# Low parts of the feed-forward weights: made by ScalarE and an adding transfer instead of by VectorE

**Profiler page.** How to read it: one execution, slowest core, us unless ns; L and a number is a source line. 1 busy time by engine, 2 the same in 40 slices (tenths; PEclk the granted TensorE clock), 3 DMA queues, 4 the chain that set the end, 5 groups by cost and what they waited for, 6 DMA issues and landing times.

```text
span 1598.8 us, 31456 instructions
## 1 busy us (share of the span) xinstructions
PE 1561.7 (98%) x12506; PEld 1526.9 (96%) x12506; DVE 1009.9 (63%) x1644; ACT 721.5 (45%) x1321; POOL 322.7 (20%) x742
## 2 busy tenths in 40 slices
PE   8999899988999999999999999999999999999999
PEld 8999787868999999999999999999999999999999
DVE  3346788874887445535567787868873455355684
ACT  4445677863444324314334537744443333144352
POOL 4702344420154012102210000002530121022000
PEclk9999999998999999999999999999999999999999
DMA  7746000053222222222232222242222222222322
GB/s 271 146 103 225 1 1 1 18 180 98 78 82 91 93 80 93 86 100 80 84 106 87 80 80 80 92 135 67 92 81 93 88 86 93 82 91 93 104 67 96
DMA packets 42635, 148.01 MB, mean 93 GB/s; under 512 B 6432, under 2 KB 8752, under 8 KB 42176
## 3 DMA queue, kind: packets, MB, share of 16 engines
q1 hardware_dynamic: 36864, 125.58, 24.4%
q0 software_dynamic: 5632, 20.48, 3.7%
HBM read 140.57 MB, written 9.10 MB: 94 GB/s over the span
## 4 chain that ended last, share of the span: by engine, by line
PE 87%; DVE 7%; ACT 3%; issue 2%; DMA 0%; POOL 0%; ACTq 0%; DVEq 0%
PE PS L2098 77%; PE PS L2262 2%; PE PS L2149 1%; PE PS L2150 1%; PE PS L2224 1%; ACT ARENA L867 1%; DVE SMALL L1399 1%; PE PS L2397 1%; DVE LO L491 1%; DVE PTSL L1239 1%; PE PS L2215 1%; DVE X L1705 1%; PE PS L2216 1%; DVE ARENA L1788 0%; ACT HI L485 0%
## 5 line engine op out<-in xcount | busy, mean ns | idle before, releaser
L2098 PE MATMUL PS<-XH,HI 128*128 128x272 f32 (+1 forms) x1936 | 406.5, 291 | 9.4 <-DVE XL L1239 8.6
L2098 PE MATMUL PS<-XH,LO 128*128 128x272 f32 (+1 forms) x1936 | 402.9, 289 | 0.0
L2098 PE MATMUL PS<-XL,HI 128*128 128x272 f32 (+1 forms) x1936 | 402.3, 288 | 0.0
L485 ACT ACTIVATE HI<-RAW 128x1024 fp32r<-128x1024 f32 x223 | 235.3, 1057 | 255.1 <-PE PS L2098 227.9
L491 DVE TENSOR_TENSOR LO<-RAW,HI 128x1024 fp32r<-128x1024 f32 x223 | 274.4, 1231 | 104.0 <-ACT HI L485 94.4
L2098 PEld LDWEIGHTS PS<-XH,HI 128*128 128x128 f32 x1936 | 306.9, 189 | 11.0 <-DVE LO L491 8.7
L2098 PE MATMUL PS<-GH,HI 128*128 128x272 f32 (+1 forms) x1504 | 313.7, 290 | 0.9 <-DVE LO L491 0.6
L2098 PE MATMUL PS<-GH,LO 128*128 128x272 f32 (+1 forms) x1504 | 311.1, 288 | 0.0
L2098 PE MATMUL PS<-GL,HI 128*128 128x272 f32 (+1 forms) x1504 | 310.5, 288 | 0.0
L2098 PEld LDWEIGHTS PS<-XL,HI 128*128 128x128 f32 x1936 | 305.9, 189 | 0.1
L2098 PEld LDWEIGHTS PS<-XH,LO 128*128 128x128 f32 x1936 | 304.7, 189 | 0.0
(11 more groups left out here) (384 smaller groups left out, 1900.1 us busy)
## 6 DMA issues: line engine op xcount, KB each, us to landing
RAW<-in_w_stream SPq DMA_DIRECT2D x223, 512.0 KB, 3.3
ARENA<-in_cache_cmp POOLq DMA_DIRECT2D x32, 128.0 KB, 3.2
out_win_old<-in_win_copy POOLq DMA_DIRECT2D x1, 4064.0 KB, 17.3
X<-in_x SPq DMA_DIRECT2D x4, 544.0 KB, 7.4
X<-in_x POOLq DMA_DIRECT2D x1, 2176.0 KB, 8.4
ARENA<-in_cache_sel POOLq DMA_DIRECT2D x16, 128.0 KB, 2.9
ARENA<-in_cache_win POOLq DMA_DIRECT2D x4, 512.0 KB, 5.3
SEL<-in_cache_sel SPq DMA_DIRECT2D x16, 128.0 KB, 2.0
```

Of the source, the lines that this page charges most:

```text
L485: nc.scalar.activation(HI[:, s * CH:(s + 1) * CH], RAW[:, (c % RAWS) * CH:(c % RAWS + 1) * CH], ACT.Copy).then_inc(hi_ready, 1)
L2098: ins = mm(PS[0:rows, b + h, 0:width], w[:, 0:rows], cols(part, h), start=first and len(parts) == 2 and n == 0, stop=last and len(parts) == 1)
```

**Timings so far.**

- time, median of 3 runs (lowest, highest): 1600.86 us (1600.57, 1601.2)
- span of the profiled execution: 1598.8 us
- TensorE matmuls busy: 1561.7 us, 98%
- VectorE busy: 1009.9 us, 63%
- ScalarE busy: 721.5 us, 45%
- GpSimd busy: 322.7 us, 20%
- DMA: 148.01 MB, mean 93 GB/s
- high parts, line 485: 223 x 1057 ns on ScalarE
- low parts, line 491: 223 x 1231 ns on VectorE

**Computes.**

```python
def conv_ffn(x, prev, w_up, conv_w, conv_b, w_down):      # w_up 1024 x 6144, w_down 3072 x 1024
    u, state = causal_dwconv(x @ w_up, conv_w, conv_b, prev)   # 3 taps along the tokens
    return (jax.nn.gelu(u[..., :D_FF]) * u[..., D_FF:]) @ w_down, state

def layer_tail(x, mix, ffn_prev, p, ...):
    h = layer_norm(ALPHA * x + mix, ln_mg, ln_mb)
    f, ffn_state = conv_ffn(h, ffn_prev, w_up, conv_w, conv_b, w_down)
    h = layer_norm(ALPHA * h + f, ln_fg, ln_fb)
    return h + jax.nn.sigmoid(h @ w_gate) * (p @ w_proj), ffn_state
```

**Modification.** For the 144 chunks of the two feed-forward layers VectorE makes no low part. ScalarE reads RAW twice: once into HI, once with a scale of -1 into LO. A transfer issued by GpSimd then adds the chunk of weights, read from device memory once more, to LO. TensorE waits for that transfer, and RAW is free for the next load once the negative is written. GpSimd issues these transfers between its taps, in the first third ahead of the tap of the same tile, in the others behind it. The other 79 chunks are split as before. The loops of SyncE and the waits on computed counts are written out with constants.

```diff
+IN_FFN = [any(C0[f"ffn{i}"] <= c < C0[f"proj{i}"] for i in (0, 1)) for c in range(N_CHUNKS)]
+def count(flags, c):
+    return sum(1 for x in flags[:c + 1] if x)
...
         def split_hi(act, c, t=None):
             s = c % SLOTS
-            act.wait_ge(raw_landed[c % RAWS], dyn(16 * (c // RAWS + 1), t, 16 * 24 // RAWS))
+            at, raw = slice(s * CH, (s + 1) * CH), RAW[:, (c % RAWS) * CH:(c % RAWS + 1) * CH]
+            act.wait_ge(raw_landed[c % RAWS], 16 * (c // RAWS + 1))
             if c >= SLOTS:
-                act.wait_ge(tile_done, dyn(LAST_USER[c - SLOTS] + 1, t, 24))
-            nc.scalar.activation(HI[:, s * CH:(s + 1) * CH], RAW[:, (c % RAWS) * CH:(c % RAWS + 1) * CH],
-                                 ACT.Copy).then_inc(hi_ready, 1)
+                act.wait_ge(tile_done, LAST_USER[c - SLOTS] + 1)
+            nc.scalar.activation(HI[:, at], raw, ACT.Copy).then_inc(hi_ready, 1)
+            if IN_FFN[c]:
+                nc.scalar.activation(LO[:, at], raw, ACT.Copy, scale=-1.0).then_inc(minus_hi, 1)
 
         def split_lo(dve, c, t=None):
+            if IN_FFN[c]:
+                return
             s = c % SLOTS
...
+        def add_weights(pool, c, t=None):
+            if not IN_FFN[c]:
+                return
+            s = c % SLOTS
+            pool.wait_ge(minus_hi, count(IN_FFN, c))
+            pool.dma_start(LO[:, s * CH:(s + 1) * CH], a["w_stream"][c * P:(c + 1) * P, :], accum_op=ALU.add)\
+                .then_inc(lo_landed[s], 16)
+
+        def weights_ready(eng, c):
+            if IN_FFN[c]:
+                eng.wait_ge(lo_landed[c % SLOTS], 16 * count(IN_FFN[c % SLOTS::SLOTS], c // SLOTS))
+            else:
+                eng.wait_ge(lo_ready, c + 1 - count(IN_FFN, c))
+
+        def raw_free(eng, c):
+            if IN_FFN[c]:
+                eng.wait_ge(minus_hi, count(IN_FFN, c))
+            else:
+                eng.wait_ge(lo_ready, c + 1 - count(IN_FFN, c))
...
+            for c in range(RAWS, N_CHUNKS):
+                raw_free(sp, c - RAWS)
...
+            lows = Splits(pool, add_weights)
...
+                lows.after(base - 1)
                 for t in range(3):
                     for n in range(16):
+                        if t == 0:
+                            lows.after(base + n)
...
                             .then_inc(tap0_done, 1)
+                        lows.after(base + 24 * t + n)
+                    for n in range(16, 24):
+                        lows.after(base + 24 * t + n)
...
             def chunk_ready(c, t=None):
-                pe.wait_ge(lo_ready, dyn(c + 1, t, 24))
+                weights_ready(pe, c)
```

More of the change, by code:

```diff
@@ L255, in build @@
         hi_ready, lo_ready = sem("hi_ready"), sem("lo_ready")
+        minus_hi = sem("minus_hi")
+        lo_landed = [sem(f"lo_landed{i}") for i in range(SLOTS)]
         tile_done = sem("tile_done")
@@ L481, in split_hi @@
             s = c % SLOTS
-            act.wait_ge(raw_landed[c % RAWS], dyn(16 * (c // RAWS + 1), t, 16 * 24 // RAWS))
+            at, raw = slice(s * CH, (s + 1) * CH), RAW[:, (c % RAWS) * CH:(c % RAWS + 1) * CH]
+            act.wait_ge(raw_landed[c % RAWS], 16 * (c // RAWS + 1))
             if c >= SLOTS:
-                act.wait_ge(tile_done, dyn(LAST_USER[c - SLOTS] + 1, t, 24))
-            nc.scalar.activation(HI[:, s * CH:(s + 1) * CH], RAW[:, (c % RAWS) * CH:(c % RAWS + 1) * CH],
-                                 ACT.Copy).then_inc(hi_ready, 1)
+                act.wait_ge(tile_done, LAST_USER[c - SLOTS] + 1)
+            nc.scalar.activation(HI[:, at], raw, ACT.Copy).then_inc(hi_ready, 1)
+            if IN_FFN[c]:
+                nc.scalar.activation(LO[:, at], raw, ACT.Copy, scale=-1.0).then_inc(minus_hi, 1)
         def split_lo(dve, c, t=None):
+            if IN_FFN[c]:
+                return
             s = c % SLOTS
-            dve.wait_ge(hi_ready, dyn(c + 1, t, 24))
+            dve.wait_ge(hi_ready, c + 1)
             nc.vector.tensor_tensor(LO[:, s * CH:(s + 1) * CH], RAW[:, (c % RAWS) * CH:(c % RAWS + 1) * CH],
                                     HI[:, s * CH:(s + 1) * CH].bitcast(F32), ALU.subtract).then_inc(lo_ready, 1)
+        def add_weights(pool, c, t=None):
[15 more added lines that the diff above has]
+                eng.wait_ge(lo_ready, c + 1 - count(IN_FFN, c))
         class Splits:
@@ L543, in _ @@
                         sp.dma_start(CACHE1[1][:, bb * 1024:(bb + 1) * 1024], a["cache_win"][4 + bb]).then_inc(win_landed, 16)
[L544 to L548, removed]
                 load(c, c % RAWS)
@@ L666, in tail @@
             def tail(layer, ph):
-                base_a = taken(O0[f"ffn{layer}"])[1] - 1
+                base, base_a = O0[f"ffn{layer}"], taken(O0[f"ffn{layer}"])[1] - 1
                 at_phase(pool, ph)
```

**Effect.** Run time went up by 1.7%.

| | before | after |
|---|---|---|
| time, median of 4 runs (lowest, highest) | 1601.03 us (1600.57, 1602.89) | 1627.55 us (1626.05, 1632.49) |
| span of the profiled execution | 1598.8 us | 1625.4 us |
| VectorE busy | 1009.9 us | 842.5 us |
| ScalarE busy | 721.5 us | 856.6 us |
| GpSimd busy | 322.7 us | 454.2 us |

The change makes the kernel slower by 1.7% (ratio 1.0171, 95% interval 1.0155 to 1.0186), about 26.6 us.

What follows compares the result with a forecast made beforehand. The prediction took TensorE to bound the feed-forward body, with nothing won there. Two layer entries add 8 to 12 us and surrounding stages may give back 1 us: 1611 us forecast, range 1602 to 1645.

Steps and rivals of the forecast that it cites:

- VectorE's work was off the path, nothing to be won in the body: Feed-forward body, 461 to 829 us: TensorE is busy for all 368.00 us, so removing VectorE low parts gains nothing.
- The entries cost 4 to 6 us each: Entry of each feed-forward layer: the new chain lands 4.2 us late, or 6 with a 7 us transfer; two layers 8 to 12.
- the forecast 457.6: Layer entry: start of the high part that began at 458.19 before, predicted to move only to about 457.6 us.
- the end of a tile at about 454.8: Layer entry: the fourth tile's end, claimed to hold back the start although three VectorE subtractions of 1.2 us go.
- the forecast 465.0 to 466.7: Layer entry: chunk landing, 457.6 + 2.1 + 5.3 = 465.0 us with a plain-length transfer, later with an adding one of 7 us.
- The body hides the chain if the addition costs under about 9 us: Steady part: the chunk lands near 608 to 611 us, wanted two tiles on at 611.8, so the chain is hidden.
- DMA near full as the risk of tens of us: Body: share about 0.85 at double cost; full engines or additions over 9 us could cost tens of us in all.

**Why the prediction was right or wrong.**

The direction was right, the size was not: 1611 us was forecast and 1627.5 us measured, a loss of 26.5 us where 10 were named. The entries of the two layers, which the prediction added up, cost about what it said. The other 16 us are three things it put at nothing: waits before the fourth down tile of each third (9.8 us), the low clock behind the entry waits (3.0) and GpSimd's order of work (3.0).

The main cause of the measured slowdown is the length of one chunk's chain: two ScalarE copies, an issue and a transfer that adds, 10.4 us where ScalarE and VectorE needed 2.3. It exceeds the lead (the time from when a chunk can be split to when TensorE wants it) at the entry of each feed-forward layer and before tile 19 of each third (tiles 0 to 15 of a third are its up tiles, 16 to 23 its down tiles). With only the 24 of the 144 chunks that these places need back on VectorE (tiles 3 to 11 of each layer and tile 19 of each third) the kernel took 1604.6 us, so these places hold 23 of the 26.5 us.

- **VectorE's work was off the path, nothing to be won in the body.** Right. VectorE lost 167 us of busy time and the time did not fall. With those 24 chunks back on VectorE and GpSimd's transfers issued behind its taps, 120 chunks still go by transfer, no new wait is left, and the time is that of the kernel before (1601.5 us, ratio 1.0006).
- **The entries cost 4 to 6 us each.** Right in mechanism and sum, 4.9 and 5.8 us by the records, but the number came out by luck: two errors cancelled. In layer 0 the high part of the chunk of tile 6 began at 454.46, not at the forecast 457.6. It began at 458.19 before, and 3.7 us is what three VectorE subtractions take; the prediction held the start back by the end of a tile at about 454.8, which did not bind. And the transfer took 8.9 us from issue to use (456.75 to 465.7), not 5.3 to 7, with the DMA engines full from 461 us on (share 1.04). So the chunk landed at 465.7, within the forecast 465.0 to 466.7. About 1 us of the 4.9 stands before the tiles 4 and 5, which the prediction did not name.
- **What a wait of 4.4 us leaves behind.** Missed. TensorE's granted clock fell to half for some 3.4 us after it (mean 0.55 over 3.7 us), which cost 1.5 us more in each layer. With the entry chunks back on VectorE both the wait and the low clock were gone, and the kernel took 1612.1 us, 15.5 us less.
- **The body hides the chain if the addition costs under about 9 us.** This is the step that failed most. The transfer stayed under that bound with 7.9 us in the median. But the bound rests on a lead of two full tiles, 12 us, which was read from one up tile and taken for all. The chunk of tile 19 can be split when tile 16 is done. TensorE does half of tile 17 before the last block of tile 16, so tile 16 ends late and only 9 us remain, where the chain takes 10.4. This happens once in each third, six times in all, and cost 1.3 to 1.9 us each, 9.8 us together. With those six chunks alone back on VectorE the kernel took 1619.1 us.
- **GpSimd's order of work.** Missed. In the first third the change puts the wait for ScalarE's negative ahead of the tap (the first step of the convolution, on GpSimd). The tap began 4.7 us after ScalarE's eviction of the tile where it is 1.2 us with the transfer issued behind it, and the last product that tile 16 needs came late, 1.5 us in each layer. With the 24 chunks back on VectorE, issuing the transfer behind the tap for the last four up tiles took the time from 1604.6 to 1601.5 us.
- **DMA near full as the risk of tens of us.** The share was estimated at 0.85 and measured at 0.78, and the adding transfer did take about twice the engine time of a plain one: 2.04 times, by the same transfer without the addition. But a share of 0.74, with 120 chunks by transfer, cost nothing by itself; what the addition cost was latency. Without the addition the landing fell from 7.9 to 4.6 us and the kernel took 1607.5 us.
- **A busier ScalarE.** It was not the cause: with both ScalarE copies and VectorE adding in place of the transfer, the kernel took 1604.4 us, and what it lost stands where VectorE waits for the second copy, a wait that the change does not have.

The share of contention in the 8.9 us at the entry was not measured by itself. That there is some is seen in SyncE's loads of 512 KB: they landed in 3.3 us before, in 3.8 us beside the adding transfers and in 3.3 us again beside the plain ones.

**What to carry to other kernels.**

When work moves from an engine that is off the path to a slower route, compare the new latency of one unit with the lead at every kind of place in the schedule, not with the lead of a typical one: find the consumer whose predecessor ends late (interleaved tiles, the entry of a stage). The shortest lead sets the price, and keeping the old route for those few units, here 24 of 144, gives nearly all of it back. A wait placed in an engine's program order delays everything behind it: issue what has slack behind what has none.

**What the hardware showed that was not expected.**

- An adding transfer of 512 KB landed in 7.9 us in the median, the same transfer without the addition in 4.6 us; the DMA engines' time for it was 2.04 times as long.
- After 4.4 us with nothing to do TensorE's granted clock went to the lower of its two levels (1.2 GHz) for some 3.4 us (a mean of 0.55 over a stretch of 3.7 us), with matmuls 0.23 us apart instead of 0.125, and then came back. In the feed-forward layers waits of up to 1.6 us left the clock as it was, and one of 2.1 us with the plain transfer. The length of one wait is not the whole of it: before either feed-forward layer, from 363.2 to 373.4 us of the kernel before, the clock was low too (0.50), with TensorE busy for 7.5 of the 10.2 us and no wait over 2.0 us.
